# Half of a gate projection's last chunk behind two turned tiles, and one tile of a top-k ranked a step earlier

## The chip, the cores and the metric

The kernel runs on one core of a Trainium2 chip. The metric is the device time of one execution in microseconds. Engines are named TensorE (PE in the profile; PEld is its weight load), VectorE (DVE), ScalarE (ACT), GpSimd (POOL) and SyncE (SP), whose queue issues all DMAs.

## What is computed

One layer of a hybrid streaming encoder on 1,024 prompt positions and 64 sample positions, in float32. Cut to what matters here:

```python
hn = rms_norm(x, g_norm) * (1 + scale) + shift
xa, za, q, k, v, zb, iq, ik, iw = split(hn @ w_in)
h  = rg_lru(causal_conv(xa))                      # 8 channel blocks, a scan over positions
ya = rms_norm(h, g_a) * silu(za)
score = sum_h iw[h] * relu(iq[h] . ik)            # indexer, masked by blocks of 64
idx = top_k(score, 256)                           # ties go to the lower key
o  = softmax(q . k[idx] * 128 ** -0.5) @ v[idx]   # 8 heads, 2 kv groups
yb = rms_norm(o, g_b) * silu(zb)
x += gate * (concat(ya, yb) @ w_out); y = rms_norm(x, g_final)
```

## The kernel before

Positions lie in one row of 1,092 columns (prompt, 4 spare, sample), cut for projections into three chunks of 364 columns (`NCH`, `CH`). A weight block of 128 output columns is a *job* `J_...`; a *set* `S_...` is its result in three PSUM banks. Each float32 product is made of three matmuls of rounded parts, hi*hi, hi*lo and lo*hi (`split3`, L597 to L599), so a chunk of a projection is 8 k-steps of three matmuls. ScalarE makes `w_hi` (L1113), GpSimd `w_lo` (L917), both with two slots. For attention and selection there are 9 tiles of 128 queries (tile 8 is the sample), and `PASSES` lists the attention passes (tile, kv group), which begin with tile 2.

The engines run one program each, in its order, and wait on semaphores. Around the change the work is this:

- **Projections.** After the indexer's and the key and value projections come eight LRU steps, then the gate projections `J_ZB` to `J_ZB + 7` ("first" to "eighth") with their sets `S_ZB` onwards. ScalarE takes a set out of PSUM with SiLU into `stage`, GpSimd multiplies it by `g_b` (`scale_zb`, L994), SP stores it (`store_zb`, L738).
- **LRU step on VectorE** (`lru_step`): L2200 makes `mult` ready for ScalarE's square root (L1300); then come the scan `hidden` (L2214) and the product `y_a` (L2219). GpSimd adds the squares of `hidden` to `hsq` (`square_hidden`), and SP stores `y_a` (`store_ya`).
- **Values and keys.** `load_values` on SP waits for the last `y_a` store, the last squares, and `bias_done` of the tiles ranked early, since these share room with the loaded data. It comes in SP's queue behind `store_ya(7)`. ScalarE rounds `v_hi` (L1353), GpSimd subtracts to `v_lo` (L1014); behind that in GpSimd's program is `split_w` of the sixth gate projection. `load_keys` waits for `v_lo`.
- **Selection on VectorE.** For tiles 2 to 8 a threshold is found bit by bit (`bit_step`, L2079), then ties at the threshold are ranked (`rank_ties`, L2153 to L2165), one tile after the other in the order of `RANK_TILES`, to give `bias`. These steps are the *parts* of `pick_part`; `PARTS_IN_SLOT` says how many of them go in each of two slots of every LRU step, and the rest follow after the LRU. The tiles ranked before `EARLY_RANKS` use the buffer `early_rank`, those before `RANKS_BEFORE_K` `tie_rank`, the others `late_rank`. VectorE's share of `k_lo` (L2238) stands between the second and third kind.
- **Attention.** `attention_order()` writes out one order of steps that all engines follow: "head" (logits of a head, `logits_of` on TensorE, L2294 on VectorE adds the bias, L1335 on ScalarE is the exponential), "turn" (a key tile of probabilities is transposed, L1789; ScalarE copies `pt_hi`, L1426; VectorE subtracts `pt_lo`, L2303), "row", "mix" (times v) and "out". The order begins: heads 0 to 3, turns 0, 1, 2, mix 0, heads 4 to 7. The third `pt_hi` buffer is a room behind `stage`; the first two lie over `h_lo`, which the projections read.

On TensorE the eighth gate projection's third chunk stands behind the logits of heads 0 to 3 and ahead of turn 0, and TensorE waits until ScalarE has taken it. On GpSimd, `scale_zb(7)` is followed by a memset of `hsq` (L1037) and then `split_q(1)`, the `q_lo` (L1002) of heads 4 to 7. On SP, `store_zb(7)` is followed by `load_wo(0)`, `load_wo(1)`, `load_zb(0)` and `load_q(2)`.

Of the kernel before, what the change touches and what calls it, by code (L numbers as in the profile page):

```python
# [22 lines left out]
F32R = mybir.dt.float32r  # L23
# [4 lines left out]
P = 128  # L28
D = 1024
KT = D // P  # L30
# [4 lines left out]
NCH = 3  # L35
# [4 lines left out]
NH, NKV, GROUP = 8, 2, 4  # L40
# [19 lines left out]
J_IQ, J_Q, J_K, J_V, J_LRU, J_ZB, J_END = 1, 5, 13, 15, 17, 33, 41  # L60
# [3 lines left out]
S_LRU, S_ZB = 17, 49  # L64
# [91 lines left out]
PT_TILES = AHEAD + 1  # L156
# [86 lines left out]
PICK_TILES = (7, 6, 5, 4, 3, 2, 8)  # L243


RANK_TILES = (2, 8, 7, 6, 3, 4, 5)
EARLY_RANKS = 2
RANKS_BEFORE_K = 4
PICK_PARTS = TOP_BIT + 2 + len(PICK_TILES)
BITS_BEFORE_LRU = 17  # L250


PARTS_IN_SLOT = [3, 1, 1, 1] + [1] * 11 + [0]


def parts_in(slot):
# [10 lines left out]
def build(nc, a):  # L267
# [6 lines left out]
    def at(name, shape, dt, off):  # L274
        return nc.alloc_sbuf_tensor_at(name, shape, dt, offset=off)
# [135 lines left out]
    zone_pt_last = z.end  # L411
# [7 lines left out]
    woa_lo = z.take("woa_lo", [P, KT, D], F32R)  # L419
    zone_pt = z.end  # L420
    pt_hi = [z.take(f"pt_hi_{n}", [P, 512], F32R) for n in range(PT_TILES - 1)]
    pt_hi.append(at("pt_hi_last", [P, 512], F32R, zone_pt_last))
    wo_raw = at("wo_raw", [P, 2, D], F32, zone_w)

    z = Zone(zone_x)
# [47 lines left out]
    w_lo_done = sem("w_lo_done")  # L473
    set_ready = sem("set_ready")
    set_read = sem("set_read")
# [37 lines left out]
    staged = [sem(f"staged_out{i}") for i in range(2)]  # L513
# [23 lines left out]
    lasts_read = sem("lasts_read")  # L537
    lasts_out = sem("lasts_out")
    ssa_ready = sem("ssa_ready")
    ssa_read = sem("ssa_read")  # L540
# [7 lines left out]
    k_lo_done = sem("k_lo_done")  # L548
    k_lo_dve = sem("k_lo_dve")
# [52 lines left out]
    with block:  # L602
# [461 lines left out]
        def _(act):  # L1064
# [95 lines left out]
            for u, (i, h, p_) in enumerate(INDEX_UNITS):  # L1160
                rows_ = tile_at(i)[1]
                n = pieces_of(i)[p_][1]
# [14 lines left out]
                if ends_chunk(u):  # L1177
                    j, c = ends_chunk(u)
# [193 lines left out]
                    split_q(0)  # L1372


            slot = (J_ZB + 7) % 2
            act.wait_ge(staged[slot], 16 * 3 + 80)
            for c in range(NCH):
                if c == NCH - 1:
                    for n in range(GROUP):
                        exponentials(n)  # L1380
                act.wait_ge(set_ready, 3 * (S_ZB + 7) + c + 1)
                nc.scalar.activation(stage[:, slot, CH * c:CH * (c + 1)], ps[:, 3 * ((S_ZB + 7) % 2) + c, 0:CH],
                                     ACT.Silu).then_inc(set_read, 1)

            def split_y(e):

# [22 lines left out]
            for kind, n in attention_order():  # L1409
                if kind == "head" and n >= GROUP:  # L1410
                    for u in due:
                        exponentials(u)
                    due = [n]
                elif kind == "turn":
                    p_, t = TURNS[n]
                    if due and due[0] // GROUP == p_:
                        exponentials(due.pop())
                    i = PASSES[p_][0]
                    rows_, kr = tile_at(i)[1], key_tiles(i)[t][1]
                    act.wait_ge(turned, n + 1)  # L1420
                    if n == PT_TILES - 1:

                        act.wait_ge(staged[(J_ZB + 6) % 2], 16 * 9)
                    if n >= PT_TILES:
                        act.wait_ge(mixed, n + 1 - PT_TILES)
                    nc.scalar.activation(pt_hi[n % PT_TILES][0:kr, 0:GROUP * rows_],  # L1426
                                         ps[0:kr, turn_bank("turn", n), 0:GROUP * rows_],
                                         ACT.Copy).then_inc(pt_hi_done, 1)
                    for p_ in due_squares:
                        square_out(p_)  # L1430
                    due_squares = []
                    for u in due:
                        exponentials(u)
                    due = []
                elif kind == "row":
                    rows_ = tile_at(PASSES[n][0])[1]
                    act.wait_ge(row_turned, n + 1)
                    if n >= 1:
                        act.wait_ge(o_norm_done, n)
                    nc.scalar.activation(inv_rows[:, 0:GROUP * rows_], ps[:, turn_bank("row", n), 0:GROUP * rows_],  # L1440
                                         ACT.Copy).then_inc(row_read, 1)
                elif kind == "prep":
                    split_y(n)
                elif kind == "out":
                    for p_ in due_squares:
                        square_out(p_)
                    due_squares = [n]
# [44 lines left out]
        def _(pe):  # L1492
# [260 lines left out]
                x.then_inc(qk_ready, 1)  # L1753


            pe.wait_ge(w_lo_done, J_ZB + 8)
            for c in range(NCH):
                pe.wait_ge(set_read, 3 * (S_ZB + 7) + c + 1 - 6)
                cols = slice(CH * c, CH * (c + 1))
                slot = (J_ZB + 7) % 2  # L1760
                for k in range(KT):
                    x = split3(k, w_hi[:, slot, k, :], w_lo[:, slot, k, :], h_hi[:, k, cols], h_lo[:, k, cols],
                               ps[:, 3 * ((S_ZB + 7) % 2) + c, 0:CH], k == 0, k == KT - 1)
                x.then_inc(set_ready, 1)
                if c == 1:

                    pe.wait_ge(ssa_read, 2)
                    pe.wait_ge(lasts_read, 1)
                    pe.wait_ge(k_lo_done, 1)
                    pe.wait_ge(k_lo_dve, 1)  # L1770
                    for n in range(GROUP):
                        logits_of(n)

            pe.wait_ge(set_read, 3 * (S_ZB + 7) + 3)
            for kind, n in attention_order():
                if kind == "head":
                    if n >= GROUP:
                        logits_of(n)
                elif kind == "turn":
                    p_, t = TURNS[n]  # L1780
                    i = PASSES[p_][0]
                    rows_, kr = tile_at(i)[1], key_tiles(i)[t][1]
                    wait_turn_bank("turn", n)

                    for h in range(GROUP):
                        u = GROUP * p_ + h
                        if t == 0:
                            pe.wait_ge(exp_done, u + 1)
                        x = nc.tensor.transpose(ps[0:kr, turn_bank("turn", n), rows_ * h:rows_ * (h + 1)],  # L1789
                                                probs_of(u)[0:rows_, P * t:P * t + kr], ident[0:rows_, 0:rows_])  # L1790
                    x.then_inc(turned, 1)
                elif kind == "row":
                    rows_ = tile_at(PASSES[n][0])[1]
                    pe.wait_ge(inv_done, n + 1)
                    wait_turn_bank("row", n)
                    for h in range(GROUP):
                        c = (GROUP * n + h) % 8
                        x = nc.tensor.transpose(ps[:, turn_bank("row", n), rows_ * h:rows_ * (h + 1)],
                                                small[0:rows_, 3, c:c + 1].broadcast_to([rows_, P]), ident[0:rows_, 0:rows_])
                    x.then_inc(row_turned, 1)  # L1800
                elif kind == "mix":
                    p_, t = TURNS[n]
                    i, g = PASSES[p_]
                    rows_ = tile_at(i)[1]
                    key, kr = key_tiles(i)[t]
                    if n == 0:
                        pe.wait_ge(v_lo_done, 2)

                        pe.wait_ge(logits, GROUP)
                    if t == 0 and p_ >= 2:  # L1810

                        pe.wait_ge(o_norm_done, p_ - 1)
                    pe.wait_ge(pt_lo_done, n + 1)
                    kt, cols = key // P, slice(P * g, P * (g + 1))
                    split3(0, v_hi[0:kr, kt, cols], v_lo[0:kr, kt, cols], pt_hi[n % PT_TILES][0:kr, 0:GROUP * rows_],
                           pt_lo[n % PT_TILES][0:kr, 0:GROUP * rows_], ps[:, 6 + p_ % 2, 0:GROUP * rows_],
                           t == 0, t == len(key_tiles(i)) - 1).then_inc(mixed, 1)
                elif kind == "fill":
                    e, k = n // KT, n % KT
                    if k == 0:  # L1820
                        pe.wait_ge(y_lo_done, e + 1)
                        if e == 0:

                            pe.wait_ge(logits, GROUP * SMALL_PASS)
                            pe.wait_ge(wo_lo_done, KT)
                        else:
                            pe.wait_ge(a_scaled, e)
                    x = out_step_of(e, k)
                    if k == KT - 1:
                        x.then_inc(proj_ready, 1)  # L1830
# [576 lines left out]
```

## Time and profile before

| what | value |
|---|---|
| time, median of 3 runs | 1073.05 us (1071.35 to 1073.94) |
| the profiled execution | 1075.49 us |
| its span, first to last instruction | 1073.7 us |
| mean granted TensorE clock | 0.981 of full speed |
| TensorE busy | 1003.4 us, 93% |
| VectorE, ScalarE, GpSimd busy | 780.2, 511.4, 391.8 us |

Times in the rows are microseconds from the start of the span. A timeline row gives start, duration, engine, line and operation, what it writes and reads, and, in brackets, how long the engine was idle before it and what released it. Matmuls overlap, so the distance between starts is their price, not the duration. The granted clock is the share of TensorE's full 2.4 GHz: 1.00 or 0.50 (1.2 GHz), and between them when a window holds both.

### The profile page before, as it was taken

The numbers are of one execution on the slowest core, as the hardware profiler recorded it, in microseconds if no ns is written. First come the engines' busy times: TensorE is split into PE (matmuls) and PEld (weight loads), VectorE is DVE, ScalarE is ACT, GpSimd is POOL, SyncE is SP. The second block draws the span as 40 slices with busy tenths as digits, with TensorE's granted clock in tenths as the row PEclk, the third lists the DMA queues.
The fourth block names the chain that finished last, engine by engine and source line by source line (L and its number), as shares of the span: only waits on it lengthen the run. The fifth ranks groups of instructions, "written<-read, shape, count | busy, mean of one in ns | idle before, by whom it ended". The sixth has DMA issues, their size and how long they took to land.

```text
span 1073.7 us, 15868 instructions
## 1 busy us (share of the span) xinstructions
PE 1003.4 (93%) x5658; PEld 900.7 (84%) x5658; DVE 780.2 (73%) x1687; ACT 511.4 (48%) x857; POOL 391.8 (36%) x247
## 2 busy tenths in 40 slices
PE   5989999999989999999999997988898699999995
PEld 3678999999989999999999996667776578888773
DVE  1677798999998999999799994666665426633445
ACT  4435766211223677777763436667776324111111
POOL 0123567221112255555557742333331332221110
PEclk9989999999999999999999999999999989999998
DMA  9712101332333022232323613343322316332221
GB/s 296 218 26 70 38 2 41 95 108 82 102 93 95 24 85 84 85 84 85 84 61 121 205 63 100 68 119 99 99 79 69 101 51 231 99 98 89 79 69 59
DMA packets 128283, 100.79 MB, mean 94 GB/s; under 512 B 12176, under 2 KB 119200, under 8 KB 128224
## 3 DMA queue, kind: packets, MB, share of 16 engines
q1 hardware_dynamic: 128224, 100.04, 31.6%
q8 instruction: 32, 0.52, 0.2%
q14 instruction: 27, 0.22, 0.1%
HBM read 74.04 MB, written 25.99 MB: 93 GB/s over the span
## 4 chain that ended last, share of the span: by engine, by line
PE 72%; DVE 13%; ACT 5%; issue 4%; DMA 3%; SPq 1%; POOL 1%; ACTq 0%; DVEq 0%
PE ps L597 21%; PE ps L598 21%; PE ps L599 21%; PE ps L1789 2%; DMA q_raw<-q_scratch 2%; PE ps L1517 2%; PE ps L1611 2%; PE ps L1612 1%; PE ps L1502 1%; DVE tie_rank L2158 1%; PE ps L1680 1%; DVE bias L2163 1%; DVE pt_lo L2303 1%; DMA x_in<-in_x_prompt 1%; DVE scores L2153 1%
## 5 line engine op out<-in xcount | busy, mean ns | idle before, releaser
L597 PE MATMUL ps<-h_hi,w_hi 128*128 128x364 f32 (+1 forms) x984 | 326.1, 331 | 4.8 <-DVE h_lo L1975 4.1
L598 PE MATMUL ps<-h_lo,w_hi 128*128 128x364 f32 (+1 forms) x984 | 324.9, 330 | 0.0
L599 PE MATMUL ps<-h_hi,w_lo 128*128 128x364 f32 (+1 forms) x984 | 324.6, 330 | 0.0
L2079 DVE TENSOR_SCALAR_CACHE_REDUCE bias<-scores,thr,pick 128x1024 bf16<-128x1024 f32 (+6 forms) x217 | 210.6, 971 | 0.1
L917 POOL TENSOR_TENSOR w_lo<-w_raw,w_hi 128x1024 fp32r<-128x1024 f32 (+1 forms) x41 | 100.9, 2462 | 287.0 <-ACT w_hi L1113 217.3
L597 PEld LDWEIGHTS ps<-h_hi,w_hi 128*128 128x128 f32 (+1 forms) x984 | 185.0, 188 | 7.0 <-issue 4.2
L598 PEld LDWEIGHTS ps<-h_lo,w_hi 128*128 128x128 f32 (+1 forms) x984 | 185.2, 188 | 2.0
L599 PEld LDWEIGHTS ps<-h_hi,w_lo 128*128 128x128 f32 (+1 forms) x984 | 185.0, 188 | 0.7
L1032 POOL TENSOR_TENSOR y_lo<-y_raw,y_hi 128x1024 fp32r<-128x1024 f32 (+1 forms) x18 | 42.7, 2372 | 124.7 <-ACT y_hi L1394 124.7
L1128 ACT ACTIVATE stage<-ps 128x364 f32<-128x364 f32 (+1 forms) x54 | 24.2, 473 | 112.4 <-PE ps L599 111.9
L2045 DVE SCALAR_TENSOR_TENSOR scores<-relu,iw,scores 128x384 f32<-128x384 f32 (+3 forms) x63 | 58.6, 973 | 11.6 <-ACT relu L1173 11.2
L2303 DVE TENSOR_TENSOR pt_lo<-ps,pt_hi 128x512 fp32r<-128x512 f32 (+2 forms) x55 | 35.6, 653 | 40.4 <-ACT pt_hi L1426 40.3
L2357 DVE SCALAR_TENSOR_TENSOR acc<-ps,rstd,acc 128x1024 f32<-128x1024 f32 (+1 forms) x9 | 11.5, 1281 | 68.3 <-PE ps L599 68.3
L1113 ACT ACTIVATE w_hi<-w_raw 128x1024 fp32r<-128x1024 f32 (+1 forms) x41 | 43.2, 1053 | 37.6 <-PE ps L599 35.0
L597 PE MATMUL ps<-woa_hi,y_hi 128*128 128x512 f32 (+1 forms) x144 | 58.0, 403 | 1.5 <-DVE acc L2277 1.5
L598 PE MATMUL ps<-woa_lo,y_hi 128*128 128x512 f32 (+1 forms) x144 | 57.3, 398 | 0.0
L599 PE MATMUL ps<-woa_hi,y_lo 128*128 128x512 f32 (+1 forms) x144 | 57.3, 398 | 0.0
L1394 ACT ACTIVATE y_hi<-y_raw 128x1024 fp32r<-128x1024 f32 (+1 forms) x18 | 18.2, 1011 | 81.6 <-PE ps L599 81.6
L597 PE MATMUL ps<-wob_hi,y_hi 128*128 128x512 f32 (+1 forms) x144 | 57.0, 396 | 0.0
L599 PE MATMUL ps<-wob_hi,y_lo 128*128 128x512 f32 (+1 forms) x144 | 56.9, 395 | 0.0
L598 PE MATMUL ps<-wob_lo,y_hi 128*128 128x512 f32 (+1 forms) x144 | 56.8, 395 | 0.0
L1002 POOL TENSOR_TENSOR q_lo<-q_raw,q_hi 128x512 fp32r<-128x512 f32 (+1 forms) x18 | 22.1, 1230 | 94.2 <-ACT q_hi L1322 94.2
(269 smaller groups left out, 2134.6 us busy)
## 6 DMA issues: line engine op xcount, KB each, us to landing
w_raw<-in_w_in SPq DMA_DIRECT2D x40, 512.0 KB, 4.6
w_mod_raw<-in_w_mod SPq DMA_DIRECT2D x8, 1024.0 KB, 12.4
y_raw<-y_scratch SPq DMA_DIRECT2D x16, 512.0 KB, 4.6
wo_raw<-in_w_out SPq DMA_DIRECT2D x10, 512.0 KB, 5.0
q_scratch<-stage SPq DMA_DIRECT2D x8, 546.0 KB, 3.6
y_scratch<-y_a SPq DMA_DIRECT2D x8, 546.0 KB, 3.5
zb_scratch<-stage SPq DMA_DIRECT2D x8, 546.0 KB, 3.2
x_in<-in_x_prompt SPq DMA_DIRECT2D x8, 512.0 KB, 8.2
```

The source lines that it names most:

```text
L597: nc.tensor.matmul(out, w_part_hi, x_hi, start=first, stop=False)
L598: nc.tensor.matmul(out, w_part_hi, x_lo, start=False, stop=False)
L599: return nc.tensor.matmul(out, w_part_lo, x_hi, start=False, stop=last)
L917: pool.tensor_tensor(w_lo[:, slot, :, 0:width], w_raw[:, slot, :, 0:width], f32(w_hi[:, slot, :, 0:width]), ALU.subtract).then_inc(w_lo_do ...
L1002: pool.tensor_tensor(q_lo[:, heads, 0:rows_], q_raw[:, :, 0:rows_], f32(q_hi[:, heads, 0:rows_]), ALU.subtract).then_inc(q_lo_done, 1)
L1032: pool.tensor_tensor(y_lo[:, e % 2, :, 0:rows_], y_raw[:, e % 2, :, 0:rows_], f32(y_hi[:, e % 2, :, 0:rows_]), ALU.subtract).then_inc(y_lo ...
L1113: nc.scalar.activation(w_hi[:, slot, :, 0:width], w_raw[:, slot, :, 0:width], ACT.Copy).then_inc(w_hi_done, 1)
L1128: x = nc.scalar.activation(d, ps[0:m, b, 0:CH], func)
L1517: x = nc.tensor.matmul(ps[:, b, P * (k % 4):P * (k % 4) + n], x_in[0:n, i, P * k:P * (k + 1)], x_diags[0:n, i, 0:n], start=True, stop=True)
L2045: x = V.scalar_tensor_tensor(out, relu[0:rows_, v % 3, 0:n], iw[0:rows_, i, h:h + 1], out, ALU.mult, ALU.add)
L2079: counted[i] = choose(V.tensor_scalar(bias[0:r, bias_at(i):bias_at(i) + n], tile_scores(i), limit, start, op, ALU.add, accum_out=cell(coun ...
L2303: V.tensor_tensor(pt_lo[n % PT_TILES][0:kr, 0:GROUP * rows_], ps[0:kr, turn_bank("turn", n), 0:GROUP * rows_], f32(pt_hi[n % PT_TILES][0:k ...
```

## The change

Two things are changed. First, the order of `RANK_TILES`: tile 3 comes third instead of fifth, `EARLY_RANKS` goes from 2 to 3, and the slot ahead of the last LRU step's L2200 takes two parts instead of one, tiles 8 and 3. So tile 3 is ranked between tile 8 and that L2200, into `early_rank`; tiles 7, 6, `k_lo`, 4 and 5 follow in their old order. `load_values` waits for three ranked tiles.

Second, the eighth gate projection's third chunk is cut after four of its eight k-steps. TensorE does the first half behind heads 0 to 3 as before, then turns 0 and 1, then the second half, then turn 2 and mix 0; its wait for ScalarE's reading stands in front of head 4. ScalarE makes all four exponentials, copies turns 0 and 1, waits for turn 2, and then reads the chunk. `pt_hi` 1 becomes the buffer behind `stage`, since the second one over `h_lo` is still read by the second half.

```diff
--- before.py
+++ after.py
@@ -243,14 +243,14 @@
 PICK_TILES = (7, 6, 5, 4, 3, 2, 8)
 
 
-RANK_TILES = (2, 8, 7, 6, 3, 4, 5)
-EARLY_RANKS = 2
-RANKS_BEFORE_K = 4
+RANK_TILES = (2, 8, 3, 7, 6, 4, 5)
+EARLY_RANKS = 3
+RANKS_BEFORE_K = 5
 PICK_PARTS = TOP_BIT + 2 + len(PICK_TILES)
 BITS_BEFORE_LRU = 17
 
 
-PARTS_IN_SLOT = [3, 1, 1, 1] + [1] * 11 + [0]
+PARTS_IN_SLOT = [3, 1, 1, 1] + [1] * 10 + [2, 0]
 
 
 def parts_in(slot):
@@ -419,7 +419,7 @@
     woa_lo = z.take("woa_lo", [P, KT, D], F32R)
     zone_pt = z.end
     pt_hi = [z.take(f"pt_hi_{n}", [P, 512], F32R) for n in range(PT_TILES - 1)]
-    pt_hi.append(at("pt_hi_last", [P, 512], F32R, zone_pt_last))
+    pt_hi.insert(1, at("pt_hi_staged", [P, 512], F32R, zone_pt_last))
     wo_raw = at("wo_raw", [P, 2, D], F32, zone_w)
 
     z = Zone(zone_x)
@@ -1372,15 +1372,19 @@
                     split_q(0)
 
 
-            slot = (J_ZB + 7) % 2
-            act.wait_ge(staged[slot], 16 * 3 + 80)
-            for c in range(NCH):
-                if c == NCH - 1:
-                    for n in range(GROUP):
-                        exponentials(n)
+            def last_gates(c):
+
+                slot = (J_ZB + 7) % 2
                 act.wait_ge(set_ready, 3 * (S_ZB + 7) + c + 1)
                 nc.scalar.activation(stage[:, slot, CH * c:CH * (c + 1)], ps[:, 3 * ((S_ZB + 7) % 2) + c, 0:CH],
                                      ACT.Silu).then_inc(set_read, 1)
+
+
+            act.wait_ge(staged[(J_ZB + 7) % 2], 16 * 3 + 80)
+            last_gates(0)
+            last_gates(1)
+            for n in range(GROUP):
+                exponentials(n)
 
             def split_y(e):
 
@@ -1418,7 +1422,9 @@
                     i = PASSES[p_][0]
                     rows_, kr = tile_at(i)[1], key_tiles(i)[t][1]
                     act.wait_ge(turned, n + 1)
-                    if n == PT_TILES - 1:
+                    if n == 2:
+                        last_gates(2)
+                    if n == 1:
 
                         act.wait_ge(staged[(J_ZB + 6) % 2], 16 * 9)
                     if n >= PT_TILES:
@@ -1753,30 +1759,40 @@
                 x.then_inc(qk_ready, 1)
 
 
-            pe.wait_ge(w_lo_done, J_ZB + 8)
-            for c in range(NCH):
-                pe.wait_ge(set_read, 3 * (S_ZB + 7) + c + 1 - 6)
+            def last_gates(c, ks):
+
                 cols = slice(CH * c, CH * (c + 1))
                 slot = (J_ZB + 7) % 2
-                for k in range(KT):
+                if ks[0] == 0:
+                    pe.wait_ge(set_read, 3 * (S_ZB + 7) + c + 1 - 6)
+                for k in ks:
                     x = split3(k, w_hi[:, slot, k, :], w_lo[:, slot, k, :], h_hi[:, k, cols], h_lo[:, k, cols],
                                ps[:, 3 * ((S_ZB + 7) % 2) + c, 0:CH], k == 0, k == KT - 1)
-                x.then_inc(set_ready, 1)
-                if c == 1:
-
-                    pe.wait_ge(ssa_read, 2)
-                    pe.wait_ge(lasts_read, 1)
-                    pe.wait_ge(k_lo_done, 1)
-                    pe.wait_ge(k_lo_dve, 1)
-                    for n in range(GROUP):
-                        logits_of(n)
-
-            pe.wait_ge(set_read, 3 * (S_ZB + 7) + 3)
+                if ks[-1] == KT - 1:
+                    x.then_inc(set_ready, 1)
+
+
+            pe.wait_ge(w_lo_done, J_ZB + 8)
+            last_gates(0, range(KT))
+            last_gates(1, range(KT))
+
+            pe.wait_ge(ssa_read, 2)
+            pe.wait_ge(lasts_read, 1)
+            pe.wait_ge(k_lo_done, 1)
+            pe.wait_ge(k_lo_dve, 1)
+            for n in range(GROUP):
+                logits_of(n)
+            last_gates(2, range(0, KT // 2))
+
             for kind, n in attention_order():
                 if kind == "head":
+                    if n == GROUP:
+                        pe.wait_ge(set_read, 3 * (S_ZB + 7) + 3)
                     if n >= GROUP:
                         logits_of(n)
                 elif kind == "turn":
+                    if n == 2:
+                        last_gates(2, range(KT // 2, KT))
                     p_, t = TURNS[n]
                     i = PASSES[p_][0]
                     rows_, kr = tile_at(i)[1], key_tiles(i)[t][1]
```

## Rows read from the trace of the kernel before

**Rows 1.** The page, part 1: busy us, share of the span, instructions by engine.

```profile
PE 1003.4 (93%) x5658; PEld 900.7 (84%) x5658; DVE 780.2 (73%) x1687; ACT 511.4 (48%) x857; POOL 391.8 (36%) x247
```

**Rows 2.** Timeline, TensorE: start, us, line, operation, idle before and its releaser.

```profile
607.66 0.41 PE L597 MATMUL ps<-h_hi,w_hi 128*128 128x364 f32 x1
...
641.82 0.34 PE L597 MATMUL ps<-k_hi,q_hi 128*128 128x384 f32 x1
...
645.68 0.44 PE L597 MATMUL ps<-k_hi,q_hi 128*128 128x384 f32 x1 [2.65 <-DVE small L2294]
...
649.70 0.33 PE L599 MATMUL ps<-h_hi,w_lo 128*128 128x364 f32 x1
...
652.21 0.33 PE L599 MATMUL ps<-h_hi,w_lo 128*128 128x364 f32 x1
653.10 1.09 PE L1789 MATMUL ps<-ident,probs_a 128*128 128x128 f32 x8 [0.56 <-ACT stage L1382]
655.17 0.66 PE L1789 MATMUL ps<-ident,probs_a 128*128 128x128 f32 x4 [0.98 <-DVE pt_lo L2303]
...
657.36 0.44 PE L597 MATMUL ps<-k_hi,q_hi 128*128 128x384 f32 x1 [0.85 <-POOL q_lo L1002]
```

**Rows 3.** Timeline, VectorE.

```profile
569.58 1.28 DVE L2200 SCALAR_TENSOR_TENSOR mult<-mult,tanh_t 128x1092 f32<-128x1092 f32 x1
...
617.50 0.48 DVE L2153 TENSOR_SCALAR scores<-scores,pick 128x512 f32<-128x512 f32 x1
...
621.25 2.54 DVE L2163 TENSOR_TENSOR bias<-bias,late_eq 128x512 bf16<-128x512 bf16 x1
...
627.35 2.29 DVE L2153 TENSOR_SCALAR scores<-scores,pick 128x640 f32<-128x640 f32 x1
...
633.51 0.49 DVE L2163 TENSOR_TENSOR bias<-bias,late_eq 128x640 bf16<-128x640 bf16 x1
634.03 0.33 DVE L2165 TENSOR_SCALAR bias<-bias 128x640 bf16<-128x640 bf16 x1
...
645.06 0.56 DVE L2294 CUSTOM_DVE_ANT_0 probs_a<-ps,bias 128x384 f32<-128x384 f32 x1
```

**Rows 4.** Windows: us; busy PE, PEld, DVE, ACT, POOL; granted clock; DMA share; GB/s.

```profile
645.60:647.30 1.70, 1.62 (x7) 1.62 (x8) 1.06 (x6) 1.45 (x5) 0.00 (x0) 0.70 0.00 0
647.30:649.70 2.40, 2.40 (x9) 2.40 (x8) 0.74 (x3) 2.13 (x6) 0.00 (x0) 0.50 0.00 0
```

**Rows 5.** Timeline, ScalarE.

```profile
570.89 1.12 ACT L1300 ACTIVATE mult<-mult 128x1092 f32<-128x1092 f32 x1 [4.83 <-DVE mult L2200]
...
592.19 2.78 ACT L1353 ACTIVATE v_hi<-v_raw 128x3072 fp32r<-128x3072 f32 x1 [6.87 <-DMA v_raw<-out_v_sample]
...
649.37 1.28 ACT L1382 ACT_TABLE_LOAD   x1
652.57 0.47 ACT L1382 ACTIVATE stage<-ps 128x364 f32<-128x364 f32 x1 [1.92 <-PE ps L599]
...
663.02 0.42 ACT L1322 ACTIVATE q_hi<-q_raw 128x256 fp32r<-128x256 f32 x1 [0.98 <-DMA q_raw<-q_scratch]
```

**Rows 6.** Timeline, GpSimd.

```profile
573.03 2.78 POOL L917 TENSOR_TENSOR w_lo<-w_raw,w_hi 128x1024 fp32r<-128x1024 f32 x1 [4.81 <-ACT w_hi L1113]
...
586.14 2.84 POOL L917 TENSOR_TENSOR w_lo<-w_raw,w_hi 128x1024 fp32r<-128x1024 f32 x1
...
595.34 7.15 POOL L1014 TENSOR_TENSOR v_lo<-v_raw,v_hi 128x3072 fp32r<-128x3072 f32 x1 [2.41 <-ACT v_hi L1354]
...
603.53 2.40 POOL L917 TENSOR_TENSOR w_lo<-w_raw,w_hi 128x1024 fp32r<-128x1024 f32 x1
...
621.13 2.38 POOL L917 TENSOR_TENSOR w_lo<-w_raw,w_hi 128x1024 fp32r<-128x1024 f32 x1 [6.33 <-ACT w_hi L1113]
623.47 3.80 POOL L1023 TENSOR_TENSOR k_lo<-k_raw,k_hi 128x1600 fp32r<-128x1600 f32 x1
...
653.12 2.01 POOL L994 TENSOR_TENSOR stage<-stage,vec 128x1092 f32<-128x1092 f32 x1 [12.28 <-ACT stage L1382]
```

**Rows 7.** Chain of waits, 505 to 690 us: start, us, what.

```profile
658.99 4.01 DMA q_raw<-q_scratch
```

## What the change will do

> **What bounds the kernel now.** I read the page's busy shares first: TensorE is busy 93% of the span, so time can only come from its gaps or from stretches at a lower clock [rows 1]. The waits of TensorE's two rows between 480 and 700 us then name one large gap there, and the timelines of the five engines around it show how the change's stretch is chained. There are eight gate projections of 12 us each; I count them first to eighth.
>
> TensorE runs without a gap until it has issued the first two logits of tile 2 (start 641.82). Then it is idle 2.65 us, until 645.68, released by VectorE [rows 2]. VectorE gives its first logits pass only at 645.06, because it is still ranking tile 5 [rows 3]. After the gap the granted clock is 0.70 and then 0.50, back to full at 649.70 [rows 4]; the clock thus has 1.2 GHz for some 3 us. What comes after is a chain of short steps: third chunk of the eighth projection, ScalarE's SiLU at 652.57 [rows 5], GpSimd's scaling at 653.12 [rows 6], its clearing of hsq and its q_lo of pass 1, and then TensorE's next heads at 657.36, which waited for that q_lo [rows 2]. The chain of waits goes the same way, from the scaling through the store of the gates to the q_raw load at 658.99 [rows 7], for which ScalarE still waits 0.98 us at 663.02 [rows 5].
>
> **Part 1: tile 3 ranked earlier, removed place.** In its old place tile 3 takes 617.50 to 627.35, 9.85 us. Its first five steps take 3.75 us (617.50 to 621.25); the last two should take 0.49 and 0.33 us, as the 640-key tile shows at 633.51 and 634.03, but took 6.1 [rows 3]. Just then GpSimd runs w_lo and, from 623.47 to 627.27, k_lo [rows 6]. Ranking alone is 3.75 + 0.49 + 0.33 = about 4.5 us. The GpSimd steps do not go away, so tile 4, next in line, will meet them. VectorE gains what is now ranked while GpSimd stands idle: about 9.85 - 4.5 = 5 us, making its logits pass ready at about 640.
>
> **Part 1, new place.** Tile 3 is ranked before the last LRU step's L2200, which now starts at 569.58 [rows 3]. Nothing else may take VectorE there, since the steps go in program order. GpSimd is idle before 573.03 (4.81 us), waiting for a w_hi on ScalarE [rows 6], and that w_hi is queued behind the square root at 570.89, which itself waits 4.83 us for L2200 [rows 5]. So GpSimd stays idle for as long as the ranking lasts; I take 4.5 us, with the old 9.85 as the upper bound and 4.5 as the lower, being nearest to a row without GpSimd beside it.
>
> The Trainium skill (SBUF — State Buffer, "SBUF: two separate sides") says that VectorE and GpSimd share one port pair as an exclusive lock for a whole instruction. The trace agrees with its stretched L2163 of 2.54 us beside w_lo; by that rule too the new place costs 4.5 us, while 9.85 would need a GpSimd instruction there.
>
> L2200 and all behind it come 4.5 us later: the last LRU step, the square root, hidden, GpSimd's squares, the y_a store, and, because SP's queue waits for these in order, the load of v. That load feeds v_hi on ScalarE, which now starts at 592.19 after waiting 6.87 us for this DMA [rows 5]. GpSimd cannot split v before (595.34, 7.15 us), and behind v in its queue is w_lo of the sixth projection, 603.53 + 2.40 = 605.93 [rows 6]. TensorE starts that projection at 607.66 [rows 2], so the cover is 1.73 us. All these steps wait for one another; I shift them together: 605.93 + 4.5 = 610.43. **A new TensorE stall of 610.43 - 607.66 = 2.77 us** is the consequence. The fifth projection's w_lo ends now at 586.14 + 2.84 = 588.98 [rows 6], becomes 593.5, and is wanted 12 us before the cached keys' transposes, at about 594.9: covered by 1.4 us. The k loads move also by 4.5; VectorE's k_lo moves the same way, so they cost nothing more.
>
> The stall equals the old gap (2.77 against 2.65) and comes also after a long full stretch, so I let it be followed by the same slow clock: 1.7 us x 0.30 + 2.4 us x 0.50 = 1.7 us [rows 4]; bounds 0 and, if all 4.1 us were at half, 2.05. Logits 0 then start at 641.82 + 2.77 + 1.7 = 646.3. By then VectorE (about 640) has been ready for long, and the old gap is gone, along with its slow clock.
>
> **Part 2: the split third chunk.** 24 matmuls follow the logits. At full clock one takes (652.21 - 649.70) / 15 = 0.167 us [rows 2], half the chunk 2.0. From logits 0 at 646.3, the hand-over of logits 2 and 3 through VectorE takes about 2.4 us (TensorE resumed 0.62 us after a VectorE pass of 0.56 started, and each set of three costs 0.5): first half from 648.7 to 650.7. The exponentials are ready at about 650.3, so no wait. Turns 0 and 1 are eight transposes, 1.09 us by the row at 653.10, of which about 1.0 before the next can go [rows 2]: 651.7. Second half to 653.7. Turn 2 takes 0.66, as at 655.17 [rows 2]: 654.35. ScalarE reads the chunk only after that, since its wait for turn 2 stands ahead of the SiLU. Its SiLU starts at 654.35, not at 652.57: **+1.8 us**.
>
> The table load for this SiLU (1.28 us at 649.37 [rows 5]) now stands behind the second pt_hi copy, ending at about 652.4; 652.4 + 1.28 = 653.7, covered by 0.65. The Trainium skill (ScalarE: Activation LUTs, "What ACT_TABLE_LOAD costs") adds a drain, 2.66 us per switch in all. By it the SiLU would start at 655.1, 0.7 later. The 1.28 of this trace is the duration that I use.
>
> What is gained here: the 0.56 us that TensorE waited at 653.10 for the SiLU [rows 2], turns 0 and 1, and the first mix, all earlier. None of this helps the next step: heads 4 to 7 wait for q_lo of pass 1, which is in GpSimd's queue behind the scaling of the eighth gate and the clearing of hsq, both waiting for the SiLU. Heads 4: 657.36 + 1.8 = 659.2, and the store, the wo and zb loads and q_raw behind it in SP's queue move as well. TensorE is idle from about 655.0 to 659.2, 4.2 us against 0.85 now [rows 2]. A slow clock after it costs, at the price above, up to 1.7; here I take nothing, since exponentials and ScalarE's q_hi wait for the q_raw DMA 0.98 us anyway [rows 5], and about 0.85 of the slow clock falls on the chain. Without that cover it would be 0.85 to 1.7 more. The other buffer for pt_hi and two moved waits issue nothing; SP gets no new DMA, GpSimd no new instruction.
>
> **The sum.** The stalls are exchanged: +2.77 and +1.7 for its clock, -2.65 and -1.7 for the old one's, +0.1 in all. The SiLU's place behind turn 2 adds 1.7, the logits' hand-over included. Its end goes from 653.04 to 654.8, **+1.8 us**; everything behind it is a closed chain with no fixed time, so it moves the same. On the profiled execution's own 1075.49 that is 1077.3; its span is 1073.7 with 1.8 around it. The runs shown have a median of 1073.05, 2.4 lower, so the prediction is 1074.9 us. 0.3% (3.2 us) is about what measurement can tell from no change; +1.8 is within.
>
> **Rivals.**
> First, no stall at the sixth projection: if v lands earlier or the cover is larger than 1.73 us, TensorE reaches the logits at 641.82 with VectorE ready, and the SiLU comes 4.5 us earlier, at 649.9: -2.6 us, 1070.4. For: VectorE does gain 5 us. Against: v_hi waits directly for its DMA and the queue behind it has no gap until w_lo.
> Second, and on the other side, slower: ranking tile 3 costs more than 4.5 us in its new place because GpSimd's instructions stretch it. Each us more is a us more of stall. It decides from 4.5 + 1.4 = 5.9 us on; with the old 9.85 the time is +1.8 + 5.35 = +7.2, 1080.2. Against: GpSimd's idle row at 573.03.
> Third, the idle 4.2 us before heads 4 brings a slow clock that the q_raw wait does not hide: +1.8 + 1.7 = +3.5, 1076.6. For: 2.65 us idle was enough at 645.68. Against: the 0.98 us wait of q_hi.
> Fourth, the stall at 607.66 comes but the clock stays full: +1.8 - 1.7 = +0.1, 1073.2, the change then doing nothing: the wait has only moved.
>
> **How the numbers follow.** Forecast 0.50, no stall 0.20, tile 3 stretched 0.08, third 0.12, fourth 0.10. With the scatter of the runs (about 1.3 us each way) around each: faster by over 0.3%: 0.02 of the forecast and 0.08 of the first rival, 0.10. Slower: 0.08 of the forecast, 0.08 of the second, 0.07 of the third, 0.23. The rest, 0.67, is within. The range goes from the first rival to the third with some scatter, 1070.2 to 1078.0; this leaves out the second and tails. The forecast's own range is 1073.2 to 1076.5.
>
> **What would show it.** Right: L2200 of the last step at about 574.1; v_hi at 596.7; w_lo of the sixth projection ending at 610.4 and TensorE idle before it about 2.8 us with a clock of 0.5 after; no VectorE wait at the logits; the SiLU behind turn 2; heads 4 released by q_lo some 4 us after the first mix. Wrong: no gap near 608, a ranking of tile 3 other than 4.5 us, or VectorE still last at the logits.

## The result, and the profile after

The changed kernel takes 1075.57 us (median of 22 runs) against 1071.53 us of 22 runs of the kernel before: ratio 1.0034, 95% interval 1.0018 to 1.0051, some 3.6 us slower (the ratio is not the quotient of the two medians, which is 1.0038). A second timing, 12 runs beside 23, gave 1.0026 (1.0005 to 1.0047). Forecast was +1.8 us, called no change by the 0.3% bound, with a range of 1070.2 to 1078.0 us: the time is within it, the sign is right, and the size is half to two thirds of what the two timings give. Single runs scatter by some 4 us each way, so a shift of 3 us is only seen over many.

The profiled execution has a span of 1076.8 us, 3.1 more than the one of before. 1.9 us of that were there before the first changed step: VectorE comes to tile 3 at 571.50, where it came to L2200 at 569.58 [rows 3]. TensorE, whose program is alike up to then, starts its transposes of the cached keys at 608.78 instead of 606.87, late by the same 1.9 us. So below I count each execution from the start of these transposes, the mark. The count ends at the first o_norm, in which VectorE scales the result of the first pass. These two rows of the kernel before are:

```profile
606.87 1.03 PE L1698 MATMUL ps<-ident,cache_k_rows 128*128 128x128 f32 x8
665.16 0.68 DVE L2313 TENSOR_TENSOR o_norm<-ps,inv_rows 128x512 f32<-128x512 f32 x1
```

VectorE after the change (start, duration, engine, line, operation):

```profile
571.50 0.47 DVE L2169 TENSOR_SCALAR scores<-scores,pick 128x512 f32<-128x512 f32 x1
...
575.92 1.29 DVE L2216 SCALAR_TENSOR_TENSOR mult<-mult,tanh_t 128x1092 f32<-128x1092 f32 x1
...
601.48 0.68 DVE L2169 TENSOR_SCALAR scores<-scores,pick 128x896 f32<-128x896 f32 x1
...
609.36 11.02 DVE L2174 TENSOR_TENSOR_SCAN tie_rank<-ones,pick,tie_eq 128x896 f32<-128x896 f32 x1
...
622.20 0.39 DVE L2181 TENSOR_SCALAR bias<-bias 128x896 bf16<-128x896 bf16 x1
...
624.37 0.55 DVE L2169 TENSOR_SCALAR scores<-scores,pick 128x640 f32<-128x640 f32 x1
...
628.52 4.82 DVE L2174 TENSOR_TENSOR_SCAN late_rank<-ones,pick,late_eq 128x640 f32<-128x640 f32 x1
...
636.38 0.33 DVE L2181 TENSOR_SCALAR bias<-bias 128x640 bf16<-128x640 bf16 x1
...
647.42 0.56 DVE L2310 CUSTOM_DVE_ANT_0 probs_a<-ps,bias 128x384 f32<-128x384 f32 x1
...
669.00 0.68 DVE L2329 TENSOR_TENSOR o_norm<-ps,inv_rows 128x512 f32<-128x512 f32 x1
```

The first and the last step of tile 6 before the change:

```profile
595.11 0.68 DVE L2153 TENSOR_SCALAR scores<-scores,pick 128x896 f32<-128x896 f32 x1
...
615.31 0.39 DVE L2165 TENSOR_SCALAR bias<-bias 128x896 bf16<-128x896 bf16 x1
```

Tile 3 now takes 571.50 to 575.92: 4.42 us, as against 9.85 [rows 3]. But the first logits pass at 647.42 is 38.64 us behind the mark; before it was 645.06 - 606.87 = 38.19. Nothing of the 5 us was kept. Tile 4 took it: from its first step to the end of its last it takes 12.34 us (624.37 to 636.71) instead of 7.01 (627.35 to 634.36 [rows 3]). Tile 6 takes 21.11 us instead of 20.59; its scan of 11.02 us is long, but other steps of it are shorter than before.

GpSimd explains where they went, and what came of the v chain:

```profile
601.78 7.06 POOL L1014 TENSOR_TENSOR v_lo<-v_raw,v_hi 128x3072 fp32r<-128x3072 f32 x1 [2.49 <-ACT v_hi L1354]
...
609.88 2.33 POOL L917 TENSOR_TENSOR w_lo<-w_raw,w_hi 128x1024 fp32r<-128x1024 f32 x1
...
625.75 2.39 POOL L917 TENSOR_TENSOR w_lo<-w_raw,w_hi 128x1024 fp32r<-128x1024 f32 x1 [7.25 <-ACT w_hi L1113]
628.09 3.90 POOL L1023 TENSOR_TENSOR k_lo<-k_raw,k_hi 128x1600 fp32r<-128x1600 f32 x1
...
656.14 2.01 POOL L994 TENSOR_TENSOR stage<-stage,vec 128x1092 f32<-128x1092 f32 x1 [12.93 <-ACT stage L1379]
...
659.05 1.26 POOL L1002 TENSOR_TENSOR q_lo<-q_raw,q_hi 128x512 fp32r<-128x512 f32 x1
```

While VectorE scans tile 6 (609.36 to 620.38), GpSimd goes from w_lo at 609.88 through the next instructions without a pause to 618.5, as it was also busy beside tile 6 before [rows 6]. While VectorE works on tile 4, w_lo and k_lo run (625.75 to 631.99). These two stood beside tile 3 before, at 621.13 and 623.47 [rows 6], and now stretch tile 4.

TensorE:

```profile
608.78 1.03 PE L1704 MATMUL ps<-ident,cache_k_rows 128*128 128x128 f32 x8
612.27 0.44 PE L597 MATMUL ps<-h_hi,w_hi 128*128 128x364 f32 x1 [2.45 <-POOL w_lo L917]
...
646.44 0.34 PE L597 MATMUL ps<-k_hi,q_hi 128*128 128x384 f32 x1
...
648.04 0.44 PE L597 MATMUL ps<-k_hi,q_hi 128*128 128x384 f32 x1 [0.39 <-DVE small L2310]
...
651.19 1.04 PE L1805 MATMUL ps<-ident,probs_a 128*128 128x128 f32 x8
...
654.05 0.60 PE L1805 MATMUL ps<-ident,probs_a 128*128 128x128 f32 x4
...
660.42 0.66 PE L597 MATMUL ps<-k_hi,q_hi 128*128 128x384 f32 x1 [5.07 <-issue]
```

Three things answer to [rows 2]. Ahead of the sixth gate projection there is a new gap of 2.45 us, released by w_lo (612.27). At the logits the gap is 0.39 instead of 2.65 us. Ahead of heads 4 there are 5.07 us where there were 0.85. The profile names no releaser there ("issue"); GpSimd's q_lo ends at 659.05 + 1.26 = 660.31, 0.11 us before.

ScalarE:

```profile
577.24 1.12 ACT L1300 ACTIVATE mult<-mult 128x1092 f32<-128x1092 f32 x1 [9.27 <-DVE mult L2216]
...
598.63 2.77 ACT L1353 ACTIVATE v_hi<-v_raw 128x3072 fp32r<-128x3072 f32 x1 [11.39 <-DMA v_raw<-out_v_sample]
...
652.32 0.59 ACT L1432 ACTIVATE pt_hi_staged<-ps 128x512 fp32r<-128x512 f32 x1
654.29 1.28 ACT L1379 ACT_TABLE_LOAD   x1 [1.38 <-PE ps L599]
655.59 0.47 ACT L1379 ACTIVATE stage<-ps 128x364 f32<-128x364 f32 x1
```

v_hi starts at 598.63, which is 10.15 us ahead of the mark, 4.5 us later than the 14.68 of before [rows 5]. The table load for the SiLU starts only at 654.29, with the end of the chunk's last matmul, not behind the copy that ends at 652.91, and the SiLU behind it at 655.59. From the mark it is 46.81 us, 1.11 more than before (45.70).

Two stretches of TensorE (window, us, busy time of PE, PEld, DVE, ACT, POOL, then the granted clock):

```profile
612.20:616.20 4.00, 3.93 (x24) 3.94 (x24) 4.00 (x1) 0.05 (x1) 4.00 (x3) 1.00 0.99 313
660.40:665.20 4.80, 4.78 (x17) 4.36 (x17) 2.20 (x8) 2.12 (x6) 0.00 (x0) 0.50 0.97 305
```

In this execution the clock stays full behind the new stall, and it is 0.50 for 4.8 us once heads 4 start. The first o_norm starts 60.22 us behind the mark (669.00 - 608.78); before it was 58.29 (665.16 - 606.87). **From the mark to there the change thus costs 1.93 us in this execution.**

### The profile page after: what moved, and what is told of

The parts are those of the page before. It is cut to its first block, busy times and chain, and to the rows that moved or that the text cites. A ratio compares the mean times of both kernels' runs of the same rounds, so it can differ in the third digit from the quotient of the medians.

```text
span 1076.8 us, 15869 instructions
## 1 busy us (share of the span) xinstructions
PE 1008.0 (94%) x5658; PEld 906.2 (84%) x5658; DVE 781.3 (73%) x1687; ACT 512.0 (48%) x857; POOL 391.4 (36%) x247
## 4 chain that ended last, share of the span: by engine, by line
PE 77%; DVE 7%; ACT 5%; issue 5%; DMA 3%; POOL 2%; SPq 1%; ACTq 0%; DVEq 0%
PE ps L597 22%; PE ps L598 22%; PE ps L599 22%; PE ps L1805 2%; PE ps L1523 2%; PE ps L1617 2%; PE ps L1618 1%; PE ps L1508 1%; DMA q_raw<-q_scratch 1%; PE ps L1686 1%; DVE early_rank L2174 1%; DMA x_in<-in_x_prompt 1%; POOL v_lo L1014 1%; DVE pt_lo L2319 1%; DMA v_raw<-out_v_sample 1%
## 5 line engine op out<-in xcount | busy, mean ns | idle before, releaser
L2095 DVE TENSOR_SCALAR_CACHE_REDUCE bias<-scores,thr,pick 128x1024 bf16<-128x1024 f32 (+6 forms) x217 | 213.8, 986 | 0.1
```

Of the source, the lines that this page charges most:

```text
L2095: counted[i] = choose(V.tensor_scalar(bias[0:r, bias_at(i):bias_at(i) + n], tile_scores(i), limit, start, op, ALU.add, accum_out=cell(coun ...
```

## The experiments

Theory: the loss comes from the split. The late SiLU is handed on by what is queued behind it: GpSimd's q_lo, SP's store and the q_raw load. Part 1 only exchanges one stall for another. Rival: the new stall of part 1 is the loss. "Late" in the table is the start of the first o_norm behind the mark, against 58.29, in the one profiled execution; the ratio is over the kernel before.

| run | late, us | ratio (95%) |
|---|---|---|
| the changed kernel | +1.93 | 1.0034 (1.0018 to 1.0051) |
| the same again | +1.93 | 1.0026 (1.0005 to 1.0047) |
| part 1 alone | +0.09 | 0.9986 (0.9965 to 1.0007) |
| split alone | +2.38 | 1.0009 (0.9989 to 1.0030) |
| split alone again | +2.30 | 1.0025 (1.0008 to 1.0042) |
| changed, reading ahead of the wait for turn 2 | +1.45 | 1.0007 (0.9987 to 1.0027) |
| changed, sixth w_lo ahead of v_lo | +5.15 | 1.0040 (1.0017 to 1.0063) |
| changed, q_lo ahead of the scaling | +2.33 | 1.0041 (1.0021 to 1.0060) |
| changed, q_lo and q_raw ahead | -3.83 | 0.9998 (0.9979 to 1.0017) |
| changed, reading, q_lo and q_raw ahead | -5.06 | 0.9986 (0.9968 to 1.0005) |
| before, q_lo and q_raw ahead | -1.99 | 0.9983 (0.9967 to 1.0000) |
| part 1 alone, q_lo and q_raw ahead | -3.11 | 0.9990 (0.9966 to 1.0015) |
| split alone, reading, q_lo and q_raw ahead | -3.92 | 0.9982 (0.9962 to 1.0003) |

### Each part alone

Part 1 alone, on the kernel before:

```diff
-RANK_TILES = (2, 8, 7, 6, 3, 4, 5)
-EARLY_RANKS = 2
-RANKS_BEFORE_K = 4
+RANK_TILES = (2, 8, 3, 7, 6, 4, 5)
+EARLY_RANKS = 3
+RANKS_BEFORE_K = 5
-PARTS_IN_SLOT = [3, 1, 1, 1] + [1] * 11 + [0]
+PARTS_IN_SLOT = [3, 1, 1, 1] + [1] * 10 + [2, 0]
```

> The kernel before with part 1 alone (tile 3 ranked ahead of the last LRU step's L2200). Theory: part 1 only exchanges stalls; TensorE stands idle some 2.6 us before the sixth gate projection and no longer 2.65 us at the logits, where the clock now stays full, so the SiLU of the third chunk ends about 1 us earlier: ratio to before 0.998 to 1.000. Rival (the new stall is what the change loses): 1.003 or more.

The split alone is the changed kernel with these lines as they were.

> The changed kernel without part 1: only the third chunk is split. Theory: the split is the loss; VectorE is late at the logits as before (2.6 us, slow clock), the SiLU comes 2 to 2.5 us later because it stands behind turn 2 and its table load is not hidden, heads 4 to 7 come as much later and at the slow clock: +3 to +4.6 us, ratio 1.003 to 1.0043. Rival (the loss is part 1's stall): within 0.1% of before.

Part 1 alone has the stall and is not slower, 0.9986. In its trace the clock does fall behind the stall, unlike in the changed kernel's. TensorE's timeline, and the window from 608.80 with the granted clock 0.60:

```profile
608.82 0.43 PE L597 MATMUL ps<-h_hi,w_hi 128*128 128x364 f32 x1 [2.43 <-POOL w_lo L917]
...
609.87 0.51 PE L599 MATMUL ps<-h_hi,w_lo 128*128 128x364 f32 x1
...
611.38 0.51 PE L598 MATMUL ps<-h_lo,w_hi 128*128 128x364 f32 x1
```

```profile
608.80:612.80 4.00, 3.98 (x15) 3.98 (x16) 4.00 (x1) 0.20 (x1) 4.00 (x2) 0.60 0.91 271
```

The distance of two matmuls goes from 0.17 to 0.30 us, and the first logits come 39.17 us behind the mark, 1.5 later than the 37.66 of the changed kernel. Still the SiLU is at 45.99, late by 0.29 only. The 1 us that it was to gain is not in this trace; with the clock full behind the stall, as in the last but one run of the table, it is at 44.55. The rival is out: the stall without the split costs nothing that can be measured. The split alone was expected at 1.003 or more and came out at 1.0009; its trace is 2.38 us late at the first o_norm, where 3 to 4.6 were expected. Together the two parts would then make less than 1.0034. So I ran both kernels again on one chip.

> The changed kernel once more, beside the split alone on one chip, since part 1 alone (0.9986) and the split alone (1.0009) do not add up to 1.0034. Theory (both parts act by what the traces show up to the first o_norm, and they are nearly independent: the changed kernel is 1.9 us late there at full clock in the new stall and 3.4 at the slow one): ratio 1.002 to 1.0035, within 0.1% of the split alone. Rival (the parts hurt each other): 0.2% or more above the split alone.

> The split alone once more. Theory: its trace is 2.4 us late at the first o_norm, so 1.0015 to 1.003, and the first timing was low by scatter. Rival: 1.001 or less again.

1.0026 and 1.0025: no difference between the split alone and the whole change. The split carries the loss. Its two timings, 1.0009 and 1.0025, agree within their intervals; that the two parts together cost some 0.1% more than the split alone is not excluded.

### Taking the stall away

Changed kernel; on ScalarE v_hi goes behind the sixth projection's w_hi, on GpSimd v_lo behind its w_lo:

```diff
 # ScalarE
-                read_zb(m, S_ZB + m)
-                if m == 2:
+                if m != 3:
+                    read_zb(m, S_ZB + m)
+                if m == 3:
                     act.wait_ge(v_in, 48)
 ...
+                    read_zb(m, S_ZB + m)
 # GpSimd
                 if m == 2:
+                    split_w(J_ZB + 5, (J_ZB + 5) % 2)
                     pool.wait_ge(v_hi_done, 2)
 ...
-                if J_ZB + 3 + m < J_END:
+                if J_ZB + 3 + m < J_END and m != 2:
```

> The changed kernel with w_hi and w_lo of the sixth gate projection ahead of v_hi and v_lo in the programs of ScalarE and GpSimd, so that the new stall of 2.6 us has no cause. Theory: TensorE reaches the logits 2.6 us earlier and there waits for VectorE again, about 2 us; ratio to before stays at 1.003 to 1.004. Rival (part 1's stall is the loss): the loss is gone, ratio 1.000 to 1.001.

The stall is gone and the time is no better, 1.0040. v and so the keys come later, and VectorE waits for k_hi:

```profile
621.32 1.82 DVE L2256 TENSOR_TENSOR k_lo<-k_raw,k_hi 128x1600 fp32r<-128x1600 f32 x1 [1.92 <-ACT k_hi L1364]
```

It is then late for the logits again, and TensorE waits for it longer than before the change:

```profile
645.90 0.69 PE L597 MATMUL ps<-k_hi,q_hi 128*128 128x384 f32 x1 [3.40 <-DVE small L2312]
```

One gap of TensorE stood for the other, as the theory has it. But 1.92 us of VectorE's lateness are new with this edit, so the run does not show what the stall alone is worth; part 1 alone does.

### What is queued behind the SiLU

First, the reading ahead of the wait for turn 2 in the changed kernel:

```diff
-                    act.wait_ge(turned, n + 1)
                     if n == 2:
                         last_gates(2)
+                    act.wait_ge(turned, n + 1)
```

> The changed kernel with ScalarE's reading of the third chunk put ahead of its wait for turn 2. Theory: SiLU and everything behind it come 1.3 us earlier than in the changed kernel (the table load is then hidden): ratio to before about 1.002. Rival (part 1's stall is the loss): as the changed kernel, 1.0034.

ScalarE's timeline of this run:

```profile
649.90 0.59 ACT L1432 ACTIVATE pt_hi_staged<-ps 128x512 fp32r<-128x512 f32 x1
650.51 1.28 ACT L1379 ACT_TABLE_LOAD   x1
651.85 0.47 ACT L1379 ACTIVATE stage<-ps 128x364 f32<-128x364 f32 x1
```

The load now runs right behind the copy. In the trace of the changed kernel the table load is an instruction of its own ahead of the SiLU, and of the two waits, the one for the chunk stands at the load and the one for turn 2 at the SiLU. With one wait fewer the load has none. The ratio is 1.0007; the expected 1.002 is within the interval, the rival's 1.0034 is not.

Then q_lo of pass 1, and the clearing of hsq, ahead of the eighth gate's scaling:

```diff
             for m in range(1, KT):
+                if m == KT - 1:
+                    pool.wait_ge(ssa_ready, 1)
+                    pool.memset(hsq[:, :], 0.0).then_inc(osum, 1)
+                    split_q(1)
                 scale_zb(m)
```

(the same three lines are left out further down, where the later calls of `split_q` stay)

> The changed kernel with the clearing of hsq and q_lo of pass 1 ahead of the eighth gate's scaling in GpSimd's program. Theory (the loss is handed on by heads 4 to 7, which wait 5.1 us for this q_lo and then run at the slow clock): heads 4 come about 4 us earlier, but q_raw of pass 2 still comes behind the store of the gates, so only 0.6 to 2 us reach the end: ratio to before 1.0015 to 1.003. Rival (what the heads wait for is of no account, the loss lies in the stall of part 1): 1.0034 as the changed kernel.

The rival's number came, 1.0041, but not for its reason. TensorE's rows show where the wait went:

```profile
654.89 0.45 PE L597 MATMUL ps<-k_hi,q_hi 128*128 128x384 f32 x1 [0.77 <-ACT stage L1381]
...
666.33 1.11 PE L1807 MATMUL ps<-ident,probs_b 128*128 128x128 f32 x4 [5.01 <-DVE pt_lo L2321]
```

Heads 4 start at 654.89, 48.73 us behind the mark instead of 51.64, without the gap of 5 us. Then there is a gap of 5.01 us ahead of turn 5. It shows fully only behind the first o_norm: at the second one this run is 4.80 us late. ScalarE sits at q_hi of pass 2, in front of the copies that TensorE needs, until the q_raw DMA has landed, 4.85 us:

```profile
654.36 0.47 ACT L1381 ACTIVATE stage<-ps 128x364 f32<-128x364 f32 x1
...
664.65 0.42 ACT L1324 ACTIVATE q_hi<-q_raw 128x256 fp32r<-128x256 f32 x1 [4.85 <-DMA q_raw<-q_scratch]
```

And SP issues that q_raw at 661.05 only, behind the store of the late gate at 656.95:

```profile
656.95 0.33 SPq L738 DMA_DIRECT2D zb_scratch<-stage  x1
...
661.05 0.51 SPq L779 DMA_DIRECT2D q_raw<-q_scratch  x1
```

So the next run has q_raw of pass 2 ahead of that store as well, and nothing else new:

```diff
             load_q(1)
+            load_q(2)
             store_zb(7)
 ...
-                if p_ + 2 < len(PASSES):
+                if 1 <= p_ < len(PASSES) - 2:
                     load_q(p_ + 2)
```

> The changed kernel with q_lo of pass 1 ahead of the scaling and q_raw of pass 2 ahead of the store, ScalarE's reading left behind turn 2. Theory (the late SiLU costs through the store and the q_raw load queued behind it): most of the loss is gone although the SiLU stays as late, ratio 0.998 to 1.001. Rival (the SiLU's own lateness and its table load are the loss): 1.002 to 1.0034.

0.9998: against the kernel before the loss is gone, with the SiLU as late as in the changed kernel (46.77 us behind the mark). SP's issues, and ScalarE's SiLU and q_hi, which now waits for nothing:

```profile
641.81 10.02 SPq L779 DMA_DIRECT2D q_raw<-q_scratch  x2
656.75 0.34 SPq L738 DMA_DIRECT2D zb_scratch<-stage  x1
```

```profile
654.17 0.47 ACT L1382 ACTIVATE stage<-ps 128x364 f32<-128x364 f32 x1
...
659.51 0.40 ACT L1325 ACTIVATE q_hi<-q_raw 128x256 fp32r<-128x256 f32 x1
```

With the reading moved too:

> The changed kernel with ScalarE's reading ahead of its wait for turn 2, q_lo of pass 1 ahead of the scaling, and q_raw of pass 2 ahead of the store. Theory: with every follower of the late SiLU taken out of its way, the split costs nothing: ratio 0.997 to 1.000. Rival (the split itself, or the stall, costs): 1.001 or more.

0.9986. The loss thus passes through two queues, GpSimd's with q_lo and SP's with the q_raw load. With q_lo freed, the load alone still carries all of it (1.0041 and 0.9998, whose intervals do not meet); the load moved without q_lo was not tried.

### Whether the split is worth anything without them

> The kernel before with the same order on GpSimd and, on SP, the load of q_raw for pass 2 ahead of the store of the eighth gate. Theory: the 0.85 us at heads 4 and the 0.98 us at q_hi of pass 2 go: 1 to 2 us faster, ratio 0.998 to 0.999. Rival (the attention's passes are bound by something else behind it): 1.000.

> Part 1 alone, with the orders of GpSimd and SP as in the run before this. Theory: the gains of part 1 alone (about 1 us) and of the orders (1 to 2 us) add up: ratio 0.997 to 0.998. Rival: no more than part 1 alone, 0.9986.

> The split alone (no part 1) with all three orders: reading ahead of the wait for turn 2, q_lo ahead of the scaling, q_raw of pass 2 ahead of the store. Theory: the split, freed of its followers, is worth as much or a little more than the kernel before with the two orders (0.9983), since heads 4 come 1 to 3 us earlier: ratio 0.996 to 0.9985. Rival (the split costs something of its own): 1.000 or more.

The two orders alone on the kernel before give 0.9983, with part 1 0.9990, with the split and its reading 0.9982, with everything 0.9986. All four lie below the interval of the changed kernel's 22 runs. They can't be told from one another, and none is clear of the kernel before (the first ends at 1.0000). So neither part adds anything that these runs can tell, and the sum expected of part 1 and the orders (0.997 to 0.998) did not come.

The first number also bears on the section above: the two orders give the kernel without the change 0.9983. Beside that, the changed kernel with the same two orders (0.9998) is 0.15% slower, with intervals that overlap. Of the 0.34%, that much may be left; the times can't tell. In the traces nothing is left: at the second o_norm the changed kernel with the orders is 2.51 us early, the kernel before with them 1.99.

The traces of the four are 2.0 to 5.1 us early at the first o_norm, their ratios make 1.1 to 1.9 us. Where the third chunk is split, a part of the rest goes at once, as the changed kernel with q_lo and q_raw ahead shows on VectorE and SP:

```profile
663.84 0.73 DVE L2338 TENSOR_TENSOR y_b<-o_norm,silu_zb 128x512 f32<-128x512 f32 x1 [1.30 <-DMA silu_zb<-zb_scratch]
660.62 0.38 SPq L818 DMA_DIRECT2D silu_zb<-zb_scratch  x1
```

VectorE waits 1.30 us for the stored gates to be loaded again, and the next logits stand behind that on VectorE. At the second o_norm this run is 2.51 us early and no longer 3.83. The two runs with the reading moved as well wait 1.50 and 1.34 us there; the two orders without the split have no such wait. So the late SiLU has a third follower, the load of the gates themselves, which can't go ahead of their store. What happens to the rest further on is not traced.

## Why the prediction was right in its sign and low in its size

- **Tile 3 in its new place, 4.5 us:** 4.42. GpSimd stood idle as foretold.
- **The stall ahead of the sixth projection, 2.77 us:** TensorE's start there is 3.49 us behind the mark instead of 0.79, 2.70 later.
- **Its slow clock, 1.7 us:** not in the changed kernel's two traces. Of the eight traces with the stall, three show it (part 1 alone, the reading moved, q_lo moved; first logits 39.2 us behind the mark) and five don't (37.65): 1.5 us in some executions. The fourth rival had its condition in these two traces, but not its +0.1.
- **VectorE ready at 640:** this step failed. 640 is 33.1 us behind the mark; the logits pass came at 38.64. I had written that GpSimd's w_lo and k_lo would meet tile 4, but had put no time to it. Tile 4 takes 5.33 us more, tile 6 0.52 more, against the 5.43 that tile 3 saves. Since TensorE was late by 2.7 us itself, little came of it, 0.39 us at the logits. In the run without the stall TensorE does wait for VectorE, 3.40 us, in which VectorE's new wait for k_hi has a part.
- **The SiLU behind turn 2, +1.8 us:** +1.11 from the mark at full clock in the stall. With that clock the prediction's own terms make +0.1 (its fourth rival), so the SiLU is 1.0 us later than they say. The table load of 1.28 us was not covered: the SiLU starts 0.94 us behind the end of turn 2 (654.05 + 0.60). I had taken the load for hidden, from the row at 649.37 [rows 5], where a single wait stood ahead.
- **Heads 4 behind GpSimd's queue, 4.2 us idle:** 5.07, foretold in its place and its releaser.
- **The slow clock after heads 4, taken as nothing:** the mis-sized term. The clock is 0.50 from 660.40 to 665.20. From heads 4 to the first o_norm it takes 8.58 us instead of 7.80, although the q_raw wait of 0.98 us, which was to cover the slow clock, is gone: ScalarE's q_hi now waits for its own exponentials and no longer for the DMA. So the slow clock costs some 1.8 us there (an estimate: 0.78 + 0.98), where I had put 0.85 on the chain.
- **The sum, +1.8:** 1.93 at the first o_norm in the trace. That this is so near is luck. The stall's slow clock, 1.7, was not there; the table load (1.0) and the clock after heads 4 (0.8) came in its place. With a slow clock in the stall it would be about 3.4 (an estimate, 1.93 + 1.5; no trace of the changed kernel has it). The ratios make 3.6 and 2.8 us. The difference between the trace and the ratios is within the intervals, in the first at its edge, and I can't place it. A part may be time at half clock further on: both traces of the changed kernel are 3.1 to 3.2 us late at the fourth o_norm, with a granted clock of 0.80 from the third to the fourth, where it was 0.90 before. But the two orders on the kernel before have 0.79 there, so this is not shown to come from the change. The third rival (+3.5) has its mechanism in the trace and is nearest in number.

## What to carry to other kernels

When work is taken from in front of a chain and put behind it, look for everything that is queued behind its result on the other engines, the DMA queue first: here a store stood in front of a load that the next pass needed, and removing one of two such waits changed nothing. A stretch of VectorE that was slow beside GpSimd was not cured here by moving the VectorE work, as GpSimd's work then met the next tile. And read both waits of an activation that switches tables: with two, one held the table load here.

## What was not expected of the hardware

An idle time of TensorE was followed by the half clock in some executions and not in others of the same instructions: behind the stall, after 2.45 us the clock stayed at 1.00 in the changed kernel and fell to 0.5 in part 1 alone after 2.43 us. The scatter of the times goes with the clock: the runs of the kernel before beside the q_lo run go from 1066.54 us at a mean granted clock of 0.988 to 1077.00 us at 0.979.
